# Key products ahead of a step's last mixing, and a head's first step with its mixing moved back

## The diff under test

In a head's first step the first mixing slot is left empty, the second mixes key tile 5, and the third mixes tiles 6, 7 and 8, behind the prompt's turn. In other even steps the split stays one, two, and the last one or two. Key products are issued in the last mixing slot ahead of the mixing; query products stay behind it. The order of the items in the two turn banks is the same as before, and the instructions of the other engines are in the same order.

```diff
@@ def mix_slots(s):
     if j % 2:
         return [None, (hh, gr, (0, 1)), (hh, gr, (2, 3, 4))]
+    if j == 0:
+        return [None, (hh, gr, (5,)), (hh, gr, (6, 7, 8))]
     return [(hh, gr, (5,)), (hh, gr, (6, 7)), (hh, gr, (8, 9) if gr == GROUPS - 1 else (8,))]
@@ the steps on PE
                     if (what, c) == ("mix", 2) and prompt_turned(s):
                         turn(prompt_turned(s), 0)
+                    if (what, c) == ("mix", 2):
+                        for it in beside(s):
+                            if it[0] == "k":
+                                beside_pe(*it)
                     if what == "mix" and mix_slots(s)[c]:
                         mix(*mix_slots(s)[c])
                 for it in beside(s):
-                    beside_pe(*it)
+                    if it[0] == "q":
+                        beside_pe(*it)
```

## What the kernel has to compute

```python
kv = (ckv_all @ w['w_kv_up']).reshape(B, Lk, N_HEADS, QK_NOPE + V_DIM)
k_nope, v = kv[..., :QK_NOPE], kv[..., QK_NOPE:]
k = jnp.concatenate([k_nope, jnp.broadcast_to(kr_all[:, :, None, :], (B, Lk, N_HEADS, QK_ROPE))], axis=-1)
...
s = jnp.einsum('bqhd,bkhd->bhqk', qblk, k, preferred_element_type=jnp.float32) * scale
p = jax.nn.softmax(s, axis=-1).astype(v.dtype)
return jnp.einsum('bhqk,bkhd->bqhd', p, v)
```

## Baseline

| | us |
|---|---|
| median of three runs | 2160.09 (2159.96 to 2160.16) |
| profiled execution | 2159.25 |
| its span | 2157.5 |
| TensorE busy | 2100.4 (97%) |
| VectorE busy | 1040.4 (48%) |
| ScalarE busy | 878.1 (41%) |
| TensorE busy in 360 to 420 us (attention, layer 0) | 58.52 of 60 |
| VectorE busy in the same stretch | 50.45 of 60 |
| ScalarE busy in the same stretch | 51.39 of 60 |

### One profiled run, no edit

One profiled execution on the slowest core, in us unless ns is written; L12 is line 12 of the kernel. 1 busy time (PEld: TensorE's weight loads), 2 busy tenths in 40 slices (PEclk: granted clock), 3 DMA queues, 4 the chain that ended last, 5 costly groups with the idle time before them and its releaser, 6 DMA issues.

```text
span 2157.5 us, 35961 instructions
## 1 busy us (share of the span) xinstructions
PE 2100.4 (97%) x13131; PEld 2030.4 (94%) x13131; DVE 1040.4 (48%) x2624; ACT 878.1 (41%) x2195; POOL 713.2 (33%) x691
## 2 busy tenths in 40 slices
PE   7999999999999999999999999999999999999997
PEld 5999889999999999999999998899999999999997
DVE  2450268888765677663152313888884111020313
ACT  2522368888721212113143214888885122121312
POOL 0023144454421233333410412444543214343252
PEclk9999999999999999999999999999999999999999
DMA  9640000000533333224246100000033111111132
GB/s 272 219 111 22 26 1 1 2 2 2 201 105 87 89 86 101 74 81 140 66 163 199 46 1 27 1 2 1 2 113 111 49 38 42 47 44 45 54 127 88
DMA packets 196446, 155.68 MB, mean 72 GB/s; under 512 B 12764, under 2 KB 188080, under 8 KB 195248
## 3 DMA queue, kind: packets, MB, share of 16 engines
q1 hardware_dynamic: 196272, 153.38, 23.3%
HBM read 124.89 MB, written 28.48 MB: 71 GB/s over the span
## 4 chain that ended last, share of the span: by engine, by line
PE 89%; DVE 4%; ACT 2%; issue 2%; POOL 0%; DVEq 0%; POOLq 0%; ACTq 0%
PE ps L1781 25%; PE ps L1783 24%; PE ps L1782 24%; PE ps L1994 6%; PE ps L2020 3%; PE ps L2021 3%; DVE probsT L1641 1%; PE ps L2038 1%; DVE mod_sums L1429 1%; PE ps L1998 1%; PE ps L1808 0%; DVE partmax L1624 0%; ACT values L1024 0%; PE ps L1799 0%; ACT probsT L983 0%
## 5 line engine op out<-in xcount | busy, mean ns | idle before, releaser
L1781 PE MATMUL ps<-xn_high,split_br 128*128 128x384 f32 x1584 | 532.3, 336 | 0.0
L1783 PE MATMUL ps<-xn_high,split_br 128*128 128x384 f32 x1584 | 530.1, 335 | 0.0
L1782 PE MATMUL ps<-xn_low,split_br 128*128 128x384 f32 x1584 | 529.9, 335 | 0.0
L1105 ACT ACTIVATE sigmoids<-ps 128x384 f32<-128x384 f32 x144 | 70.4, 492 | 618.1 <-PE ps L1783 618.0
L1147 POOL TENSOR_TENSOR split_br<-raw,split_br 128x1024 fp32r<-128x1024 f32 x81 | 195.1, 2410 | 380.5 <-ACT split_br L810 380.5
L1781 PEld LDWEIGHTS ps<-xn_high,split_br 128*128 128x128 f32 x1584 | 298.0, 188 | 0.0
L1782 PEld LDWEIGHTS ps<-xn_low,split_br 128*128 128x128 f32 x1584 | 297.9, 188 | 0.0
L1783 PEld LDWEIGHTS ps<-xn_high,split_br 128*128 128x128 f32 x1584 | 297.8, 188 | 0.0
L1641 DVE TENSOR_TENSOR probsT<-ps,probsT 128x384 fp32r<-128x384 f32 x384 | 213.1, 555 | 82.2 <-ACT sum_inv_rows L990 39.1
L967 ACT ACTIVATE probs<-ps,negmax 128x384 f32<-128x384 f32 x384 | 223.8, 583 | 2.6 <-DVE negmax L1629 0.7
L983 ACT ACTIVATE probsT<-ps 128x384 fp32r<-128x384 f32 x384 | 188.5, 491 | 77.6 <-PE ps L1994 41.6
(11 more groups left out here) (238 smaller groups left out, 4088.2 us busy)
## 6 DMA issues: line engine op xcount, KB each, us to landing
raw<-in_w_in SPq DMA_DIRECT2D x74, 512.0 KB, 4.0
raw<-in_w_mod SPq DMA_DIRECT2D x48, 512.0 KB, 5.3
park_high<-xn_high SPq DMA_DIRECT2D x6, 1536.0 KB, 6.4
park_low<-xn_low SPq DMA_DIRECT2D x6, 1536.0 KB, 10.7
xn_high<-park_high SPq DMA_DIRECT2D x2, 4608.0 KB, 14.8
rows<-in_x_sample SPq DMA_DIRECT2D x16, 512.0 KB, 6.3
raw<-in_w_out SPq DMA_DIRECT2D x16, 512.0 KB, 6.8
rows_mid<-rows SPq DMA_DIRECT2D x9, 512.0 KB, 2.6
```

The lines of the kernel that those rows point to most:

```text
L1781: mm(out, wh, xh, start=first, stop=False)
L1782: mm(out, wh, xl, start=False, stop=False)
L1783: return mm(out, wl, xh, start=False, stop=last)
```

## Forecast, written ahead of the run

TensorE was taken to set the time. Gains of 5.3 (head starts), 3.4 (key product copies) and 1 us (second key product) sum to 9.7, less 1.5 for new waits: 2152 us predicted, range 2147 to 2157.5.

## On the chip

New time over old: 0.9945, so faster.

The changed kernel takes 2148.56 us (median of five runs, 2147.63 to 2149.70) against 2160.16 us before (five runs, 2159.96 to 2161.63): 11.6 us less, a ratio of 0.9945 with a 95% interval of 0.9934 to 0.9957.

What follows compares the result with a forecast made beforehand.

Steps and rivals of the forecast that it cites:

- TensorE sets the time and a wait saved on it is time saved: In attention: TensorE is nearly always busy, and a wait of its own is lost unless a later wait hides it.
- the head's start pays by the third turn being sooner: Head's first step: third turn sooner, so ScalarE's copy and VectorE's low part come up to 0.38 us sooner.
- 0.38 us per head start or 5.3 us: ScalarE's idle time for the third turn, taken as the gain in each of 14 first steps: 5.3 us.
- key products ahead of the mixing take the wait for their copy away: Next step's second turn, which waited 0.28 us, should find its bank free; all 3.4 us should go.
- The 1 us behind the second key product: Turns behind a head's second key product: perhaps 1 us less waiting for VectorE's low part.
- The strongest way to slower: Sooner key products need the second turn's bank; late low parts could lose 15 us, giving about 2165 us; slower 0.06.
- 14 head starts: First steps of seven heads in two layers, each counted as gaining 0.38 us.
- The 1.5 us set aside for new waits: Taken off the summed gain for new small waits on the mixing bank and the turn banks.

## Review

### Why the prediction was right

**The main cause.** TensorE's span in attention held repeated stalls of about half a microsecond in which it waited for a PSUM bank to be read out by another engine, and the change put work of its own into them without adding any. At a head's start the turn of the next step (a turn transposes a third of a tile's probabilities) waited for VectorE's low part of the head's third turn; with the new mixing slots alone the kernel took 2154.49 us against 2160.07, and in its trace each of 14 first steps is 0.47 us shorter, 6.6 us, while the last step of each layer is 0.25 us longer. Behind a key product the next step's second turn waited for ScalarE's two copies of it; with the key products moved alone the kernel took 2154.86 us, 5.2 us less. Together: 2148.56 us, 11.6 us less than 2160.16.

**That TensorE sets the time and a wait saved on it is time saved: right.** Its busy time stayed (2100.4 and 2099.9 us), and later waits did not grow: those on the mixing bank are 3.8 us before and after, and steps further on in a head kept their length within 0.03 us. Other engines had room: in the stretch from 360 to 420 us VectorE and ScalarE were busy 51 and 53 of 60 us after the change.

**That the head's start pays by the third turn being sooner: right, and shown.** Moving only the third turn ahead, with the second where it was, gave the whole 0.47 us per step (2153.49 us). Moving only the second turn ahead gave nothing (2160.46 us): ScalarE was ready earlier and idled 0.48 us for the third turn, 0.38 before.

**The size of that term, 0.38 us per head start or 5.3 us: too small.** The prediction took it from ScalarE's idle time ahead of the copy, as if the instruction before it had to end first by its row. With the third turn alone moved ahead, the copy starts 0.04 us after the turn ends, at 368.34 where the row ahead of it on ScalarE ends at 368.43. Two mixing tiles moved behind the third turn make that turn 0.47 us sooner (1.96 us after the step's first turn in place of 2.43), and copy, low part and next turn all moved by that. Idle time between two rows was a bound too low by 0.09 us, times 14. In the changed kernel the two ends have met: the next turn starts 0.12 us after the last mixing matmul, with no wait of its own left, and VectorE's low part ends 0.14 us ahead of it, 0.15 before the change.

**That key products ahead of the mixing take the wait for their copy away: right, undersized.** The prediction counted the 3.4 us that matmuls waited, 0.28 us each. The steps gave back 0.47 to 0.49 us each. A matmul's idle time leaves out the part of the stall that lies under the end of the matmul before: that matmul's row is 0.28 us long, but an unstalled turn starts only 0.12 us after its start. The stalled turn started 0.56 us after it, 0.44 us late, and the weight loads idled 0.47 us. Twelve stalls at 0.48 us are 5.7 us, and 0.3 us is taken back below. The Trainium skill says in "Perfetto Trace Analysis", under "Identifying the Most-Contended Engine", that the busy share of matmuls is no good measure of how close a kernel is to the roofline, because pipelined TensorE instructions look smaller in a trace, and it names the busy share of weight loads as one of two measures to use instead. In this trace the two shares are 97% and 94% before, so the loads show more idle time, as they do in this wait.

**That it is the bank and not ScalarE being late: shown.** With the copies put behind ScalarE's next high part, that part came 0.9 us sooner after its turn, but the bank came free later, and the kernel took 2178.57 us against 2159.88; behind the third head's first key product the weight loads idled 1.17 us where they had idled 0.47, and the step grew by 0.69.

**The 1 us behind the second key product: wrong.** The prediction expected turns there to wait less for VectorE. The first turn behind that key product waits for VectorE's low part as before, 0.20 us where it was 0.16; it was not the key product that it waited for.

**The strongest way to slower: there, but small.** The prediction feared up to 15 us from key products that wait for a turn bank. A key product placed sooner needs the bank of the second turn, which VectorE leaves within a tenth of a microsecond of the key product's new place. It now waits: the second matmul of the first key product starts 0.34 us after the first (335.36 to 335.70) where it was 0.23 (336.14 to 336.37), and its step is 0.08 to 0.10 us longer. The third key product's weight load shows 0.17 us, but its step is no longer than before. That costs about 0.6 us over three heads in each of two layers against 5.7 gained, partly made up by 0.3 us less in the steps at j=3. Similarly the prompt's turn at a head's start now comes 0.17 us late for the second turn's bank; of the 0.68 us that the next turn's stall had cost, about 0.5 is left, which is the 0.47 us of the step.

**What the prediction left out.** It counted 14 head starts. The new mixing slots also act in the last step of each layer, where the emptied slot had filled a wait: 0.23 and 0.26 us lost, 0.5 us in all. With the first slot left as it was and only the third turn moved ahead (2153.49 us), these two steps lost nothing. The 1.5 us set aside for new waits thus stand against 0.6 us in key steps and 0.5 us here; what the prompt's turn loses at head starts is already inside the 0.47 us.

**The point.** 2152 against 2148.56 us: the terms were 5.3 + 3.4 + 1 - 1.5 = 8.2 us; by the traces they are 6.6 us at head starts, 5.4 us in key steps and 0.5 us lost in the last steps, 11.5 us. Two terms that were too small, by 1.3 and 2.3 us, make the difference; the 1 us that did not come hid a part of it.

### What to carry to other kernels

Where one engine is nearly always busy and its waits repeat, list for each wait which buffer it is for and who frees it, and look for work of the waiting engine that can stand between the producer and the wait; here two mixing tiles and a reordered product were enough, with no instruction added. Price a wait of TensorE from matmul start to matmul start against the same pair without a wait, rather than by the idle time between matmul rows: a wait of 0.28 us by its row was 0.44 us late and gave back 0.48. The idle time of the weight loads came close there (0.47 us) but was too much ahead of the prompt's turn, 0.31 us for a turn that came 0.17 us late. Price a move by how far the producer itself moves, not by the idle time of the engine behind it. Look at the last pass of a pipeline by itself: a slot that is free to move elsewhere may be filling a wait there. Then subtract step lengths between the two traces: gains and new waits of a tenth of a microsecond show up there one by one.

### What had not been expected

A change of order on ScalarE cost more than the whole change of order on TensorE gave: moving the copies of a key product behind one more instruction cost 18.7 us, about 0.6 to 0.85 us for each of 24 key products, though ScalarE's share of the span is 41%. And rows of neighbouring ScalarE instructions overlap: the copy of a turn starts 0.09 us before the row of the accumulator's read ahead of it ends.
